# A transformer layer with state-space scan: product operands of 544 columns in place of 548

## The edit

The operands of all products (the normed input, attention, y, the feed-forward's product) and the input, output and scratch for them hold 544 columns; halves are 272. The buffers of the convolutions and the scan keep the gap and 548 columns (GW). A tile that goes into such a buffer is multiplied in parts of 256 and 288 columns (or 272 twice for the first two gate tiles), and is evicted by two instructions in place of one, for prompt and sample. The feed-forward's tanh and silu, and the store of y, are also split in two. Three zero fills go (two of `h`, one of the attention scratch), and some are added for the gap of `raw`, `dt_v` and `fr`.

```diff
-GAP = 4
-S0 = T + GAP
+S0 = T
 TW = S0 + S
 HW = TW // 2
+GAP = 4
+GS0 = T + GAP
+GW = GS0 + S
+CUT = T // 2
+def gapped_parts(dst, psum, s, cut=CUT):
+    lo, hi = psum[:, 2 * s, :], psum[:, 2 * s + 1, :]
+    if cut == CUT:
+        parts = [(halves(dst[:, 0:T]), psum[:, 2 * s:2 * s + 2, 0:CUT])]
+    else:
+        parts = [(dst[:, 0:cut], lo[:, 0:cut]), (dst[:, cut:T], hi[:, 0:T - cut])]
+    return parts + [(dst[:, GS0:GW], hi[:, T - cut:TW - cut])]
...
-            def multiply(self, pe, out, hi, lo, first, last, done=None):
+            def multiply(self, pe, s, hi, lo, first, last, done=None, cut=HW):
...
-                for h in range(2):
-                    cols = slice(h * HW, (h + 1) * HW)
+                for h, (a, b) in enumerate(((0, cut), (cut, TW))):
                     for j, (w, x) in enumerate(((wh, hi), (wh, lo), (wl, hi))):
-                        mm = pe.matmul(out[:, h, :], w, x[:, cols], start=first and j == 0, stop=last and j == 2)
+                        mm = pe.matmul(psum[:, 2 * s + h, 0:b - a], w, x[:, a:b], start=first and j == 0, stop=last and j == 2)
...
-                    pool.memset(h[0][:, T:S0], 0.0).then_inc(const_s, 1)
-                    pool.memset(h[1][:, T:S0], 0.0).then_inc(const_s, 1)
...
-                        sp.dma_start(scratch["att"][:, :, T:S0], zeros[:, 0:KB * GAP].rearrange("p (a b) -> p a b", a=KB)).then_inc(copy_s, 16)
...
+                        pool.memset(raw[:, :, LEAD + T:LEAD + GS0], 0.0).then_inc(init_s, 1)
...
-                    sp.dma_start(scratch["y"][g * P:(g + 1) * P, :], y[:].rearrange("p a b -> p (a b)")).then_inc(gout_s, 16)
+                    dst = scratch["y"][g * P:(g + 1) * P, :].rearrange("p (a b) -> p a b", a=2)
+                    sp.dma_start(dst[:, :, 0:T], y[:, :, 0:T]).then_inc(gout_s, 16)
+                    sp.dma_start(dst[:, :, S0:TW], y[:, :, GS0:GW]).then_inc(gout_s, 16)
...
-                    act.activation(halves(raw[:, t, LEAD:]), slot(t % 2), ACT.Copy).then_inc(evac_s, 1)
+                    for part, found in gapped_parts(raw[:, t, LEAD:], psum, t % 2):
+                        ins = act.activation(part, found, ACT.Copy)
+                    ins.then_inc(evac_s, 1)
...
-                            w.multiply(pe, slot(t % 2), hp_hi[:, k, :], hp_lo[:, k, :], k == 0, k == KB - 1)
+                            w.multiply(pe, t % 2, hp_hi[:, k, :], hp_lo[:, k, :], k == 0, k == KB - 1,
+                                       cut=HW if g == GROUPS - 1 else CUT)
...
-                act.activation(halves(fr[f % 2][:, LEAD:]), slot(f % 2), ACT.Copy).then_inc(fe_s, 1)
+                for part, found in gapped_parts(fr[f % 2][:, LEAD:], psum, f % 2, HW if f < 2 else CUT):
+                    ins = act.activation(part, found, ACT.Copy)
+                ins.then_inc(fe_s, 1)
...
-                act.activation(th[:], cvf[f % 2][:], ACT.Tanh).then_inc(fth_s, 1)
+                for a, b in ((0, 0), (S0, GS0)):
+                    L = S if a else T
+                    ins = act.activation(th[:, a:a + L], cvf[f % 2][:, b:b + L], ACT.Tanh)
+                ins.then_inc(fth_s, 1)
...
-                w.multiply(pe, slot(2 * up + f % 2), hq_hi[:, k, :], hq_lo[:, k, :], k == 0, k == KB - 1)
+                w.multiply(pe, 2 * up + f % 2, hq_hi[:, k, :], hq_lo[:, k, :], k == 0, k == KB - 1, cut=HW if up else CUT)
```

More of the change, by code:

```diff
@@ L53 @@
 GP_W, GP_B, GP_CTX, GP_D, GP_N = 0, 16, 20, 32, 34
-SCAN = [(128 * c, 128) for c in range(T // 128)] + [(S0, S)]
+SCAN = [(128 * c, 128) for c in range(T // 128)] + [(GS0, S)]
+FLAT = [(128 * c, 128) for c in range(T // 128)] + [(S0, S)]
 RAW_SLOTS, HL_SLOTS = 3, 2
@@ L329, in _ @@
                     take_row(1)
-                    act.wait_ge(const_s, 3)
                     for t in range(KB):
@@ L451, in build_layer @@
         with ExitStack() as loop_st:
-            raw = sb(loop_st, "raw", [P, GT, LEAD + TW])
+            raw = sb(loop_st, "raw", [P, GT, LEAD + GW])
             gp_all = sb(loop_st, "gp_all", [P, GROUPS, GP_N])
@@ L679, in build_layer @@
                 v_sb = sb(st, "v_sb", [P, 5, 256])
[L680 to L688, removed]
+                dt_v = sb(st, "dt_v", [32, GW])
+                dt_n = sb(st, "dt_n", [32, GW])
+                dt_e = sb(st, "dt_e", [32, GW])
+                dt_l = sb(st, "dt_l", [32, GW])
+                dt = sb(st, "dt", [32, GW])
+                da = sb(st, "da", [32, GW])
+                acs = sb(st, "acs", [32, GW])
+                edt = sb(st, "edt", [32, GW])
+                nacs = sb(st, "nacs", [32, GW])
                 dt_par = sb(st, "dt_par", [32, 2])
@@ L735, in _ @@
                         sp.dma_start(o["v_s"][0:WIN - S, :], i["cache_v"][S:WIN, :]).then_inc(copy_s, 16)
-                        n_copy = 15
+                        n_copy = 14
                         def load_block(p, n, j):
@@ L789, in _ @@
                         pool.memset(zeros[:], 0.0).then_inc(init_s, 1)
+                        pool.memset(dt_v[:, T:GS0], 0.0).then_inc(init_s, 1)
                         pool.memset(raw[:, :, 0:LEAD], 0.0).then_inc(init_s, 1)
+                        pool.memset(raw[:, :, LEAD + T:LEAD + GS0], 0.0).then_inc(init_s, 1)
                         pool.memset(acs[:], 0.0).then_inc(init_s, 1)
@@ L816, in _ @@
                                 act.wait_ge(in_s, 80)
-                                act.activation(halves(dt_v[:]), psum[0:32, 2 * (n % 2):2 * (n % 2) + 2, 0:HW], ACT.Identity,
-                                               bias=dt_par[:, 0:1]).then_inc(evac_s, 1)
+                                for part, found in gapped_parts(dt_v, psum[0:32], n % 2):
+                                    ins = act.activation(part, found, ACT.Identity, bias=dt_par[:, 0:1])
+                                ins.then_inc(evac_s, 1)
                                 act.activation(a_exp[:], dt_par[:, 1:2], ACT.Exp).then_inc(e_s, 1)
@@ L836, in _ @@
                                                        bias=acs[:, c0 + L - 1:c0 + L]).then_inc(sc_s, 1)
-                                    act.wait_ge(init_s, 5)
-                                act.activation(halves(raw[:, n - G0, LEAD:]), slot(n % 2), ACT.Copy).then_inc(evac_s, 1)
+                                    act.wait_ge(init_s, 7)
+                                for part, found in gapped_parts(raw[:, n - G0, LEAD:], psum, n % 2):
+                                    ins = act.activation(part, found, ACT.Copy)
+                                ins.then_inc(evac_s, 1)
                                 if n == AT - 1:
@@ L869, in _ @@
                         dve.wait_ge(e_s, 3)
-                        dve.wait_ge(init_s, 5)
+                        dve.wait_ge(init_s, 7)
                         link(dve, dve.scalar_tensor_tensor(out=dt[:], in0=dt_v[:], scalar=0.0, in1=dt_l[:], op0=ALU.max, op1=ALU.add))
@@ L903, in _ @@
                                 if n >= EARLY:
-                                    w.multiply(pe, slot(n % 2), hp_hi[:, k, :], hp_lo[:, k, :], k == 0, k == KB - 1)
+                                    w.multiply(pe, n % 2, hp_hi[:, k, :], hp_lo[:, k, :], k == 0, k == KB - 1,
+                                               cut=CUT if n == DT or n >= G0 else HW)
                                 if V0 < n <= G0 and k == 3:
@@ L910, in _ @@
                                     pe.wait_ge(row_s, 2)
-                                    for a, (c0, L) in enumerate(SCAN):
+                                    for a, (c0, L) in enumerate(FLAT):
                                         out = psum[0:L, 4 + j, a * P:a * P + P] if a < 4 else psum[0:L, 6 + j, 0:P]
@@ L959, in build_layer @@
             with ExitStack() as st:
[L960 to L964, removed]
+                cv = sb(st, "cv", [P, GT, GW])
+                th = [sb(st, f"th{n}", [P, GW]) for n in range(2)]
+                acs_b = sb(st, "acs_b", [P, HPG, GW])
+                e_b = sb(st, "e_b", [P, HPG, GW])
+                c_s_ = sb(st, "c_dec", [P, HPG, GW])
                 xdt = [sb(st, f"xdt{n}", [P, HPG, HD]) for n in range(2)]
@@ L969, in build_layer @@
                 dec = [sb(st, f"dec{n}", [P, HPG, P]) for n in range(2)]
-                y = sb(st, "y", [P, 2, TW])
+                y = sb(st, "y", [P, 2, GW])
                 h_p = sb(st, "h_p", [P, HPG, HD])
@@ L991, in load_decay @@
                     sp.dma_start(acs_b[:], scratch["acs"][g * HPG:(g + 1) * HPG, :].unsqueeze(0)
-                                 .to_broadcast((P, HPG, TW))).then_inc(acsb_s, 16)
+                                 .to_broadcast((P, HPG, GW))).then_inc(acsb_s, 16)
                 def store_sample_state(sp, g):
@@ L1012, in sync_group @@
                         store_y(sp, g - 1)
-                        sp.wait_ge(gout_s, 48 * g)
+                        sp.wait_ge(gout_s, 64 * g)
                     sp.dma_start(h_s0[:].rearrange("p a b -> p (a b)"), i["state"][g * P:(g + 1) * P, :]).then_inc(h0_s, 16)
```

(52 more changed lines are left out.)

## The program it belongs to

```python
hn = rmsnorm(x, p['norm_mix_pre']) * (1 + sc1) + sh1
proj = hn @ p['w_in']                                # all projections
z, xbc, dt, q, k, v, gates = jnp.split(proj, IN_SPLITS, axis=-1)
y_ssm, conv_new, h_new = ssm_branch(z, xbc, dt, ...) # causal conv of 4 taps, silu, scan in chunks
y_att = swa_prompt(q, k, v, sinks)                   # or swa_cached, for the sample
merged = g_ssm * (y_ssm @ p['w_ssm_out']) + g_att * (y_att @ p['w_att_out'])
x = x + g1 * rmsnorm(merged @ p['w_out'], p['norm_mix_post'])
hn = rmsnorm(x, p['norm_ffn_pre']) * (1 + sc2) + sh2
gate, up = jnp.split(hn @ p['w_ffn_in'], 2, axis=-1)
gate, ffn_new = causal_dwconv(gate, ffn_ctx, p['ffn_conv_w'], p['ffn_conv_b'])   # 3 taps
f = (jax.nn.silu(gate) * up) @ p['w_ffn_out']
x = x + g2 * rmsnorm(f, p['norm_ffn_post'])
```

## Baseline

| | |
|---|---|
| three runs, us | 1371.32, 1365.49, 1371.09; median 1371.09 |
| the profiled execution, us | 1368.96, its span 1367.2 |
| granted TensorE clock, mean | 0.983 |
| TensorE matmul busy | 1304.9 us (95%) |
| VectorE, ScalarE, GpSimd busy | 793.9, 524.1, 520.7 us |
| products of 274 columns, L188 | 3 x 2516 = 7,548 |
| products of 274 columns, L200 | 3 x 240 = 720 |
| eviction of a tile of 548 columns (L1064) | 42, mean 612 ns |
| the same in the feed-forward stage (L2277) | 22, mean 627 ns |
| a ScalarE instruction of 32 columns (L337) | mean 398 ns |
| longest waits of TensorE | first modulation weights 14.6 us, ACT qk L814 5.0, DVE fs L2316 2.4, ACT fr L2277 2.2 |

### One profiled run, no edit

The page is one execution under the profiler, slowest core; times in us unless marked ns, Lnnn a source line. Parts: engine busy times, 40 slices in busy tenths (PEclk is TensorE's granted clock), DMA queues, the critical chain, the costliest instruction groups (busy, mean ns, idle before and its releaser), DMA issues. The chain is left out here.

```text
span 1367.2 us, 24867 instructions
## 1 busy us (share of the span) xinstructions
PE 1304.9 (95%) x10225; PEld 1234.7 (90%) x10225; DVE 793.9 (58%) x1346; ACT 524.1 (38%) x931; POOL 520.7 (38%) x314
## 2 busy tenths in 40 slices
PE   4899999999999999999999999999899999999996
PEld 2799888999999999999989999887899999999995
DVE  4455138889899898894881003376655555531224
ACT  5324245545545455453642222452333333322221
POOL 0033224233333332333754434542444545425341
PEclk8999999999999999999999999999999999999998
DMA  9287343444343424334433232661223232214211
GB/s 376 73 269 234 117 124 84 123 120 122 115 132 100 131 97 122 120 106 142 163 108 92 79 93 78 251 230 48 65 92 93 78 94 79 92 48 122 79 47 67
DMA packets 76033, 164.26 MB, mean 120 GB/s; under 512 B 28464, under 2 KB 44496, under 8 KB 71552
## 3 DMA queue, kind: packets, MB, share of 16 engines
q1 hardware_dynamic: 75920, 162.67, 37.5%
HBM read 147.03 MB, written 16.07 MB: 119 GB/s over the span
## 5 line engine op out<-in xcount | busy, mean ns | idle before, releaser
L166 POOL TENSOR_TENSOR w_lo<-raw_w,w_hi 128x1024 fp32r<-128x1024 f32 x130 | 323.8, 2491 | 494.0 <-ACT w_hi L160 494.0
L188 PE MATMUL psum<-hp_hi,w_hi 128*128 128x274 f32 x1236 | 377.1, 305 | 10.7 <-ACT qk L814 5.0
L188 PE MATMUL psum<-hp_lo,w_hi 128*128 128x274 f32 x1236 | 360.9, 292 | 0.0
L188 PE MATMUL psum<-hp_hi,w_lo 128*128 128x274 f32 x1236 | 360.4, 292 | 0.0
L188 PEld LDWEIGHTS psum<-hp_hi,w_hi 128*128 128x128 f32 x1236 | 235.8, 191 | 22.8 <-issue 10.9
L188 PEld LDWEIGHTS psum<-hp_lo,w_hi 128*128 128x128 f32 x1236 | 237.9, 192 | 0.9
L188 PEld LDWEIGHTS psum<-hp_hi,w_lo 128*128 128x128 f32 x1236 | 236.4, 191 | 0.0
L160 ACT ACTIVATE w_hi<-raw_w 128x1024 fp32r<-128x1024 f32 x132 | 139.4, 1056 | 213.6 <-PE psum L188 183.3
L188 PE MATMUL psum<-hq_hi,w_hi 128*128 128x274 f32 x448 | 132.2, 295 | 2.0 <-DVE mrg L1740 1.9
L188 PE MATMUL psum<-hq_hi,w_lo 128*128 128x274 f32 x448 | 130.4, 291 | 0.0
L188 PE MATMUL psum<-hq_lo,w_hi 128*128 128x274 f32 x448 | 129.8, 290 | 0.0
(11 more groups left out here) (327 smaller groups left out, 2850.0 us busy)
## 6 DMA issues: line engine op xcount, KB each, us to landing
raw_w<-in_w_grp SPq DMA_DIRECT2D x58, 512.0 KB, 3.8
raw_w<-in_w_ffn_in SPq DMA_DIRECT2D x44, 512.0 KB, 3.6
raw_w<-in_w_ffn_out SPq DMA_DIRECT2D x22, 512.0 KB, 3.5
acs_b<-mem_acs SPq DMA_DIRECT2D x8, 1096.0 KB, 5.9
ada<-in_w_ada SPq DMA_DIRECT2D x8, 1024.0 KB, 15.9
ada_g<-in_w_ada SPq DMA_DIRECT2D x8, 1024.0 KB, 8.6
raw_w<-in_w_ssm SPq DMA_DIRECT2D x16, 512.0 KB, 3.5
ada_o<-in_w_ada SPq DMA_DIRECT2D x8, 1024.0 KB, 8.0
```

The lines of the kernel that those rows point to most:

```text
L166: eng.tensor_tensor(flat(w_lo[self.hl_slot(n)]), raw_w[self.raw_slot(n)][:], flat(w_hi[self.hl_slot(n)]).bitcast(F32), ALU.subtract).then_ ...
L188: mm = pe.matmul(out[:, h, :], w, x[:, cols], start=first and j == 0, stop=last and j == 2)
```

## On the chip

The kernel now needs 0.69% less time.

| | before | after |
|---|---|---|
| median of 7 runs, us | 1369.22 (1365.49 to 1371.32) | 1358.15 (1355.43 to 1364.46) |
| ratio | 1 | 0.9931, 95% interval 0.9913 to 0.995 |
| the profiled execution, its span, us | 1368.96, 1367.2 | 1356.58, 1354.5 |
| mean granted clock in it | 0.983 | 0.984 |
| TensorE busy, us | 1304.9 | 1292.0 |

The changed kernel is faster by 0.69% (about 9.4 us), with an interval of 0.50 to 0.87%. That ratio is not the one of the medians, which differ by 11.1 us (0.81%); 6.5 us had been expected. Some of that is the starting point: the forecast began at 1371.1 us, the median of three runs, where seven give 1369.22.

The account below looks back on a forecast made before the run. The prediction took TensorE to bound the kernel nearly everywhere the change acts. From 1371.1 us it took off 7.3 us and added 0.8 us for exposed evictions, giving about 1364.6 us, range 1359.5 to 1369.5.

Parts of the forecast that it names:

- TensorE bounds the kernel: Nearly everywhere the change acts: TensorE busy 150.00 of 150, 298.11 of 300 and 147.73 of 150 us; its saving is the kernel's.
- two columns are worth 0.85 ns: Per product on TensorE: 127.3 ns at 274 columns, 173.9 at 384, so 0.42 ns a column and about 11 ns fixed.
- 8,268 x 0.85 = 7.0 us: Saving on TensorE over all 7,548 and 720 products of 274 columns, each shortened by two columns.
- parts of 256 and 288 columns cost the same sum as two of 272: Split products on TensorE: unequal parts cost no extra time, as long as the price stays linear in columns.
- the second eviction instruction runs in slack: 70 evictions each gain a ScalarE instruction of 32 columns, 0.4 us; nearly all hidden, 0.5 to 1 us exposed.
- The way to the slower side: Scan loop: TensorE sees 0.4 us more for each of 42 evictions, 17 us against 7 saved, 1381 us; slower had chance 0.06.
- The chances: Whole kernel: faster by over 0.5% 0.46, within 0.5% 0.48, slower 0.06.
- the sum, 7.3 us saved and 0.8 us added: Whole kernel: 7.0 us from columns and about 0.3 us from smaller savings, less 0.8 us added: 1371.1 to about 1364.6 us.

## Looking back

### Why the prediction was right in direction and short in size

The main cause of the outcome: TensorE's rate bounds the kernel, and its products came closer by 1.51 ns for two reasons. There are two columns fewer in each, and every operand now begins at a multiple of 32 bytes. On one chip the kernel before took 1366.97 us. The changed kernel took 1362.57 us with its operands laid out so that products begin at all multiples of 8 bytes, as they had before, and 1357.67 us as it is: 4.4 us came with the columns, and 4.9 us with the starts. The shares are not known closely: by the ratios to the kernel before, 0.37% (interval 0.21 to 0.52) came with the columns, of 0.60% (0.44 to 0.76) in all, and by the distance 0.91 ns (127.18 to 126.27) and 0.61 ns (to 125.66). With the starts all 8 bytes past a multiple of 16, nothing of the gain was left (1367.13 us, where the kernel before took 1368.98), although each product had its two columns fewer. The median, 1358.15 us, lies just outside the range that was forecast, 1359.5 to 1369.5 us.

- That TensorE bounds the kernel and a shorter product goes straight to the end: right. TensorE's busy time fell by 12.9 us, the span of the profiled execution by 12.7 us, and TensorE's idle time stayed at 62 us.
- That two columns are worth 0.85 ns, from the rates of 274 and 384 columns: right. With 272 of 274 columns and all else as before, the distance fell by 0.84 ns. The time alone would not have shown it: by the ratio it fell by 0.15% (0.02 to 0.28), where 0.84 ns on 8,268 products are 0.5%.
- That this is all that a product gains, 8,268 x 0.85 = 7.0 us: this is the step that failed. It took the price of a product to hang on its number of columns alone. Before the change, half the products began 8 bytes past a multiple of 16 and were 127.8 ns apart, the others 126.6 ns. The rate of 274 columns in the sum was an average over both kinds; that of 384 columns came from products that all begin at multiples of 16. The narrower rows took the dearer kind away: distance 125.67 ns in all, 12.5 us by the count of products. The trace of the kernel before already held the 1.2 ns between the kinds, though not their cause: there the cheaper ones are all first halves of a row, and the dearer ones all second halves.
- That parts of 256 and 288 columns cost the same sum as two of 272: right, (118.36 + 132.70) / 2 = 125.53 ns against 125.76.
- That the second eviction instruction runs in slack, with 0.5 to 1 us exposed: right that it runs in slack, and no exposed part was seen. In the scan loop it took 185 ns and not the 0.4 us taken from another instruction of 32 columns:

The group of evictions in the scan loop before (busy us, mean ns | idle before them, us):

```profile
L1064 ACT ACTIVATE raw<-psum 128x548 f32<-128x548 f32 x42 | 25.7, 612 | 14.7 <-PE psum L188 14.7
```

And the two groups of the changed kernel:

```profile
L1081 ACT ACTIVATE raw<-psum 128x512 f32<-128x512 f32 x42 | 24.5, 583 | 13.9 <-PE psum L201 13.9
...
L1081 ACT ACTIVATE raw<-psum 128x32 f32<-128x32 f32 x42 | 7.8, 185 | 0.0
```

The pair takes 768 ns where one instruction took 612, and TensorE's idle time did not grow: TensorE's weight loads waited 1.3 us in all for these evictions, before and after. The way to the slower side, in which TensorE would see 0.4 us for each of 42 evictions, did not come about.
- The chances gave 0.48 to a difference within half a per cent and 0.46 to a larger gain. The gain was 0.69%, its interval reaching down to 0.50%, on the side that was held slightly less likely; the sum, 7.3 us saved and 0.8 us added, had put the kernel just short of that half a per cent, at 0.47%.

The distances account for more than the time does: 12.5 us at the full clock, against 11.1 us between the medians (9.4 us by the ratio), and 9.3 us between the medians of another chip. The granted clock moves the time by as much from run to run: the kernel before took 1363.40 us at a mean clock of 0.986 and 1372.06 us at 0.980 on one chip. Why the runs with 272 of 274 columns were granted a little less clock than the kernel before (0.981 against 0.983 on average, some 2 us), and why their time fell by even less than that explains, stays open.

### What to carry to other kernels

Where TensorE runs products back to back, count the products in a fixed stretch, or take the distance from start to start; busy time stays at 100% through a change of rate. Before a row's width is set, look at the bytes at which the halves and rows of the moving operand begin: here, rows and halves in whole multiples of 32 bytes were worth about as much as dropping the padding. Rows of 552 columns in place of 548, multiplied in parts of 272 and 276, gave 0.4% with no column removed (in a kernel whose evictions were not fitted to these parts). A change that drops padding changes both, and only runs that hold one of them fixed tell which it was.

### What the runs showed of the hardware

In the changed kernel with rows of 546 columns, a product of 272 columns of float32 was 125.3 ns from the next when its moving operand began at a multiple of 16 bytes, and 127.3 ns when it began 8 bytes past one, in one and the same execution (some 740 averages of each). Counted from the start of the operand's buffer, 8, 24, 40 and 56 bytes within 64 were alike there, 127.0 to 127.7 ns, and 0, 16, 32 and 48 were nearly alike, 124.9 to 125.8 ns. The Trainium skill, "SBUF — State Buffer", Specifications (TRN2), says that SBUF has 16-byte cachelines and that crossing into a new one pays a penalty; it names no time for it. By that rule 272 columns that begin on a line fill 68 lines, and 69 when they begin 8 bytes into one (if the buffers themselves begin on a line), and the traces agree in the direction of the step: 2.0 ns here, 1.5 ns with 272 of 274 columns. But 274 columns, 1,096 bytes, touch 69 lines at either start, and before the change they too were 126.6 and 127.8 ns apart. So the number of lines does not account for the step by itself. What happens inside the chip at it, no run here shows.

Nor is the start byte the whole of it. In the changed kernel's product of y, where all products begin at multiples of 32 bytes, the first halves of a row are 127.3 ns apart and the second halves 124.9 ns. Before the change they were 126.7 and 127.6 ns: the second halves brought the whole gain there, and the first halves, with two columns fewer, came no closer. It is not the multiple of 32 that does this, for with rows of 552 columns the first halves of y, 272 columns that begin at multiples of 32 too, were 124.8 ns apart. Why it is so was not tried.
